# The last two weight blocks of two output projections taken for one half of the rows and then for the other

## The diff under test

In `wo` and in `b_w_out` the last two units (2 and 3 of the last group) are multiplied for row tile 0 first, then for row tile 1. Residual, squares, mean, power and scaling of the last group are done tile by tile. In front of the mlp, rows of one tile are transposed four column tiles at a time; column tiles 0 to 7 are modulated in four pieces of 128 columns each instead of two of 256, and the first two mlp units are multiplied for tile 0 and then for tile 1. VectorE alone scales the rows there, and splits of mlp weights are placed between those steps. At the end tile 0 is scaled by ScalarE and stored, then the halves of tile 1 are scaled by VectorE and ScalarE and stored. The same matmuls, transposes and bytes remain.

```diff
         assert count["load"] == len(LOADS)
-        for half in range(2):
-            for t, through in enumerate((final_act, final_dve)):
-                cols = slice(half * W1, (half + 1) * W1)
-                sp.wait_ge(through, half + 1)
-                sp.dma_start(out[t * P:(t + 1) * P, cols], rows3[:, t, cols]).then_inc(out_sent, 16)
+        for t, half, through, n in ((0, 0, final_act, 1), (0, 1, final_act, 2), (1, 0, final_dve, 1), (1, 1, final_act, 3)):
+            cols = slice(half * W1, (half + 1) * W1)
+            sp.wait_ge(through, n)
+            sp.dma_start(out[t * P:(t + 1) * P, cols], rows3[:, t, cols]).then_inc(out_sent, 16)
         sp.wait_ge(out_sent, 64)
...
             pool.tensor_tensor(rstd_o, mean_o, neghalf[:, 0:1], ALU.pow).then_inc(rstd_ready, 1)
-        def root(n, width, i=None, per=0):
+        def root(n, width, i=None, per=0, first=0):
             pool.wait_ge(mean_ready, plus(n + 1, per, i))
-            pool.tensor_tensor(rstd[:, 0:width], mean[:, 0:width], neghalf[:, 0:width], ALU.pow).then_inc(rstd_ready, 1)
+            at = slice(first, first + width)
+            pool.tensor_tensor(rstd[:, at], mean[:, at], neghalf[:, 0:width], ALU.pow).then_inc(rstd_ready, 1)
         root(RMS["rows"], 4)
...
         pool.dma_start(res3, a["x"].rearrange("(t p) n -> p t n", p=P)).then_inc(x_in, 16)
-        root(RMS["mlp"], 2)
+        for t in range(T):
+            root(RMS["mlp"] + t, 1, first=t)
         pool.wait_ge(xt_ready, BUILD["hidden"])
...
         pool.dma_start(fin_w, a["final_norm_w"].partition_broadcast(P)).then_inc(fin_in, 16)
-        root(RMS["final"], 2)
+        for t in range(T):
+            root(RMS["final"] + t, 1, first=t)
     @block.scalar
...
             split(u0 + 4 * i + 5, 1)
-        def squares(n, group, junk):
-            act.wait_ge(acc_freed, group + 1)
+        def squares(n, group, junk, tiles=range(T)):
             cols = slice(n * NW, (n + 1) * NW)
-            for t in range(T):
+            for t in tiles:
+                if len(tiles) == 1 and t == 0:
+                    act.wait_ge(first_rows_added, 1 if group < GROUP["mlp"] else 2)
+                else:
+                    act.wait_ge(acc_freed, group + 1)
                 act.activation(junk[:, t, cols], res3[:, t, cols], ACT.Square, accum_out=sq_part[:, t, n:n + 1])\
                    .then_inc(sumsq_ready, 1)
+        def build_rows(g, t, k, dst):
+            act.wait_ge(turned, BUILD["mlp"] + g + 1)
+            if g >= 2:
+                act.wait_ge(xt_ready, BUILD["mlp"] + g - 1)
+            for n in range(4):
+                on = slice(n * P, (n + 1) * P)
+                ins = act.activation(mtmp[:, g % 2, on], turn[:, g % 2, on], ACT.Identity, scale=scale_x[:, k + n:k + n + 1],
+                                     bias=shift_x[:, k + n:k + n + 1])
+            link(ins)
+            act.activation(dst[:, k:k + 4, t * P:(t + 1) * P], v3(mtmp[:, g % 2, :], P), ACT.Copy).then_inc(hi_rounded, 1)
         for n in range(4):
...
                 build_mix(3)
-            split(UNIT["wo"] + 4 * n + 3, 3)
-            squares(n, GROUP["wo"] + n, rows3)
-        act.wait_ge(rstd_ready, RMS["mlp"] + 1)
-        for n in range(4):
-            cols = slice(n * NW, (n + 1) * NW)
-            act.activation(rows3[:, 0, cols], res3[:, 0, cols], ACT.Copy, scale=rstd[:, 0:1]).then_inc(normed_act, 1)
-        for g in range(8):
+            split(UNIT["wo"] + 4 * n + 3, 3 if n < 3 else 1)
+            if n < 3:
+                squares(n, GROUP["wo"] + n, rows3)
+        u0 = 2 * UNIT["mlp"]
+        squares(3, GROUP["wo"] + 3, rows3, (0,))
+        split_halves(u0, 2)
+        build_rows(0, 0, 0, xhi)
+        split_halves(u0 + 2, 1)
+        squares(3, GROUP["wo"] + 3, rows3, (1,))
+        build_rows(1, 0, 4, xhi)
+        split_halves(u0 + 3, 1)
+        build_rows(2, 1, 0, xhi)
+        build_rows(3, 1, 4, xhi)
+        for g in range(4, 8):
             build(BUILD["mlp"] + g, 2 * g, xhi, lambda k: scale_x[:, k:k + 1], lambda k: shift_x[:, k:k + 1])
...
                 squares(OUT_DONE[i - 1], GROUP["b_out"] + OUT_DONE[i - 1], fin_junk)
-        squares(3, GROUP["b_out"] + 3, fin_junk)
-        act.wait_ge(rstd_ready, RMS["final"] + 1)
-        act.wait_ge(weighted, 1)
-        for half in range(2):
-            part = rows3[:, 0, half * W1:(half + 1) * W1]
-            act.activation(part, part, ACT.Copy, scale=rstd[:, 0:1]).then_inc(final_act, 1)
+        for t in range(T):
+            squares(3, GROUP["b_out"] + 3, fin_junk, (t,))
+            act.wait_ge(rstd_ready, RMS["final"] + t + 1)
+            act.wait_ge(weighted, t + 1)
+            for half in range(t, 2):
+                part = rows3[:, t, half * W1:(half + 1) * W1]
+                act.activation(part, part, ACT.Copy, scale=rstd[:, t:t + 1]).then_inc(final_act, 1)
     @block.vector
...
             dve.tensor_copy(cvec, sc).then_inc(modw_ready, 1)
-        def mean_of_blocks(sums, eps):
+        def mean_of_blocks(t, sums, eps):
             dve.wait_ge(sumsq_ready, sums)
-            link(dve.tensor_reduce(mean[:, 0:T], sq_part, AX.X, ALU.add))
-            dve.tensor_scalar(mean[:, 0:T], mean[:, 0:T], 1.0 / D, eps, ALU.mult, ALU.add).then_inc(mean_ready, 1)
+            link(dve.tensor_reduce(mean[:, t:t + 1], sq_part[:, t:t + 1], AX.X, ALU.add))
+            dve.tensor_scalar(mean[:, t:t + 1], mean[:, t:t + 1], 1.0 / D, eps, ALU.mult, ALU.add).then_inc(mean_ready, 1)
         dve.wait_ge(silu_exp, 1)
...
                 build_mix(3)
-            split_halves(2 * (u0 + 3), 5 if n < 3 else 4)
+            split_halves(2 * (u0 + 3), 5 if n < 3 else 2)
             if n == 0:
...
             dve.wait_ge(modcol_taken, 1 + CONDITIONS1 + 12)
-            group_done(u0 + 3)
             cols = slice(n * NW, (n + 1) * NW)
-            link(dve.tensor_tensor(gated_out, banks(n), bc(ga_b[:, cols].unsqueeze(1), [P, T, NW]), ALU.mult))
-            dve.tensor_tensor(res3[:, :, cols], res3[:, :, cols], gated_out, ALU.add).then_inc(acc_freed, 1)
             if n < 3:
+                group_done(u0 + 3)
+                link(dve.tensor_tensor(gated_out, banks(n), bc(ga_b[:, cols].unsqueeze(1), [P, T, NW]), ALU.mult))
+                dve.tensor_tensor(res3[:, :, cols], res3[:, :, cols], gated_out, ALU.add).then_inc(acc_freed, 1)
                 split_halves(2 * (u0 + 5) + 1, 1)
-        mean_of_blocks(4 + 4 * T, EPS1)
-        dve.wait_ge(rstd_ready, RMS["mlp"] + 1)
+        def add_rows(t):
+            link(dve.tensor_tensor(gated_out[:, t, :], banks(3)[:, t, :], ga_b[:, cols], ALU.mult))
+            return dve.tensor_tensor(res3[:, t, cols], res3[:, t, cols], gated_out[:, t, :], ALU.add)
+        def norm_rows(t, n):
+            part = slice(n * NW, (n + 1) * NW)
+            dve.wait_ge(rstd_ready, RMS["mlp"] + t + 1)
+            dve.tensor_scalar(rows3[:, t, part], res3[:, t, part], rstd[:, t:t + 1], None, ALU.mult).then_inc(normed, 1)
+        def build_rows(g, t, k):
+            tok = slice(t * P, (t + 1) * P)
+            dve.wait_ge(hi_rounded, BUILD["mlp"] + g + 1)
+            dve.tensor_tensor(xlo[:, k:k + 4, tok], v3(mtmp[:, g % 2, :], P), xhi[:, k:k + 4, tok].bitcast(F32), ALU.subtract)\
+               .then_inc(xt_ready, 1)
+        dve.wait_ge(first_rows_done, 1)
+        add_rows(0).then_inc(first_rows_added, 1)
+        mean_of_blocks(0, 4 + 4 * T - 1, EPS1)
+        split_halves(2 * UNIT["mlp"], 1)
         for n in range(4):
-            cols = slice(n * NW, (n + 1) * NW)
-            dve.tensor_scalar(rows3[:, 1, cols], res3[:, 1, cols], rstd[:, 1:2], None, ALU.mult).then_inc(normed, 1)
-        split(UNIT["mlp"] + 1, 1)
-        for g in range(8):
+            norm_rows(0, n)
+        group_done(UNIT["wo"] + 15)
+        add_rows(1).then_inc(acc_freed, 1)
+        build_rows(0, 0, 0)
+        split_halves(2 * UNIT["mlp"] + 1, 1)
+        mean_of_blocks(1, 4 + 4 * T, EPS1)
+        split_halves(2 * UNIT["mlp"] + 2, 1)
+        norm_rows(1, 0)
+        build_rows(1, 0, 4)
+        norm_rows(1, 1)
+        split_halves(2 * UNIT["mlp"] + 3, 1)
+        build_rows(2, 1, 0)
+        norm_rows(1, 2)
+        build_rows(3, 1, 4)
+        norm_rows(1, 3)
+        for g in range(4, 8):
             build(BUILD["mlp"] + g, 2 * g, xhi, xlo, shift=True)
...
                     split_halves(first + 9 + at["halves"] * q, 1)
-        def add_output(name, n):
-            part = res3[:, :, n * NW:(n + 1) * NW]
-            dve.tensor_tensor(part, banks(GROUP[name] + n), part, ALU.add).then_inc(acc_freed, 1)
+        def add_output(name, n, tiles=slice(0, T)):
+            part = res3[:, tiles, n * NW:(n + 1) * NW]
+            return dve.tensor_tensor(part, banks(GROUP[name] + n)[:, tiles], part, ALU.add)
         dve.wait_ge(masks_in, 16)
...
             split(UNIT["b_out"] + i + 2, 1)
-            if i in OUT_DONE:
+            if i in OUT_DONE and i < 15:
                 n = OUT_DONE[i]
```

(85 more changed lines are left out.)

## The program it belongs to

```python
def rmsnorm(x, w):
    xf = x.astype(jnp.float32)
    y = xf * lax.rsqrt(jnp.mean(xf * xf, axis=-1, keepdims=True) + EPS)
    return (y * w.astype(jnp.float32)).astype(x.dtype)

def modulate(x, w, shift, scale):
    return rmsnorm(x, w) * (1 + scale) + shift
...
        mix = token_mixer(q, k_all, v_all, p[..., P_OFF:G_OFF], p[..., G_OFF:], lam, lam_init,
                          subln_w[l], pool_w[l], pool_scale[l], w_a_up[l], w_b_up[l], w_o[l])
        x = x + ga * mix
        x = x + gm * sq_relu_mlp(modulate(x, norm_mlp_w[l], sm, cm), w_ff1[l], w_ff2[l])
...
    return (o * jax.nn.silu(z)) @ w_out
...
        x = x + out.astype(x.dtype)
    return rmsnorm_2(x, final_norm_w)
```

## Where the time went without the edit

| | us |
|---|---|
| median of three executions (lowest, highest) | 2432.7 (2429.71, 2436.46) |
| the profiled execution, its own time | 2430.11 |
| its span in the profile | 2428.3 |
| TensorE busy | 2337.6 (96%) |
| VectorE, ScalarE, GpSimd busy | 1414.1, 1076.9, 65.1 |
| TensorE in 838 to 851 us (last units of `wo`) | 12.95 of 13.00 busy, 58 matmuls, granted clock 1.00 |
| TensorE in 851 to 857 us | 0.03 of 6.00 busy, granted clock 0.90 |
| TensorE in 857 to 863.5 us | 3.77 of 6.50 busy, granted clock 0.50 |
| longest single TensorE wait on another engine's work there | 6.0, for the scaled rows |

### Profiler output for the unedited kernel

How to read it: one execution, slowest core, us unless ns; L and a number is a source line. 1 busy time by engine, 2 the same in 40 slices (tenths; PEclk the granted TensorE clock), 3 DMA queues, 4 the chain that set the end, 5 groups by cost and what they waited for, 6 DMA issues and landing times.

```text
span 2428.3 us, 30999 instructions
## 1 busy us (share of the span) xinstructions
PE 2337.6 (96%) x12248; PEld 1866.9 (77%) x12248; DVE 1414.1 (58%) x2096; ACT 1076.9 (44%) x1597; POOL 65.1 (3%) x88
## 2 busy tenths in 40 slices
PE   4999999999999989999999999999999999999998
PEld 2777786776667877877878888778888887788976
DVE  2344455666555556666655555564577545568864
ACT  3443324444433453343344444454555454456643
POOL 2000000111000000000000000000000000000000
PEclk9999999999999999999999999999999999999999
DMA  9755645677788646576575555555433565433233
GB/s 320 248 201 181 213 151 191 239 246 258 280 298 295 194 161 233 202 248 227 198 243 181 187 190 190 173 173 178 170 122 122 191 226 192 142 121 103 88 132 111
DMA packets 234708, 474.85 MB, mean 196 GB/s; under 512 B 7624, under 2 KB 10032, under 8 KB 233312
## 3 DMA queue, kind: packets, MB, share of 16 engines
q1 hardware_dynamic: 230736, 456.16, 54.9%
q0 software_dynamic: 3536, 16.94, 2.1%
q10 hardware_dynamic: 320, 0.13, 0.0%
HBM read 471.10 MB, written 2.10 MB: 195 GB/s over the span
## 4 chain that ended last, share of the span: by engine, by line
PE 82%; DVE 6%; issue 5%; DMA 5%; ACT 2%; SPq 0%; DVEq 0%; ACTq 0%; POOL 0%; POOLq 0%
PE acc L1656 21%; PE acc L1658 21%; PE acc L1657 21%; DMA raw<-in_w_mod 3%; PE acc L2038 2%; PE acc L2040 2%; PE acc L2041 2%; DMA raw<-in_w_ff 2%; DVE qkv L1312 1%; PE aux L1681 1%; PE acc L2082 1%; PE acc L1681 1%; PE turn L2096 1%; DVE wlo L1003 1%; PE aux L2116 1%
## 5 line engine op out<-in xcount | busy, mean ns | idle before, releaser
L1003 DVE TENSOR_TENSOR wlo<-raw,whi 128x1024 fp32r<-128x1024 f32 x674 | 818.9, 1225 | 796.8 <-ACT whi L553 786.1
L553 ACT ACTIVATE whi<-raw 128x1024 fp32r<-128x1024 f32 x674 | 709.1, 1059 | 1003.3 <-PE acc L1658 867.6
L1656 PE MATMUL acc<-whi,xhi 128*128 128x512 f32 x1536 | 614.1, 400 | 11.0 <-DVE wlo L1003 5.4
L1658 PE MATMUL acc<-whi,xlo 128*128 128x512 f32 x1536 | 602.0, 392 | 0.0
L1657 PE MATMUL acc<-wlo,xhi 128*128 128x512 f32 x1536 | 601.8, 392 | 0.0
L1656 PEld LDWEIGHTS acc<-whi,xhi 128*128 128x128 f32 x1536 | 290.5, 189 | 104.7 <-issue 33.4
L1658 PEld LDWEIGHTS acc<-whi,xlo 128*128 128x128 f32 x1536 | 290.2, 189 | 62.4
L1657 PEld LDWEIGHTS acc<-wlo,xhi 128*128 128x128 f32 x1536 | 290.6, 189 | 58.0 <-issue 0.2
L1656 PE MATMUL acc<-whi,hhi 128*128 128x512 f32 x512 | 202.9, 396 | 10.2 <-DVE wlo L1003 8.2
L1658 PE MATMUL acc<-whi,hlo 128*128 128x512 f32 x512 | 199.4, 390 | 0.0
L1657 PE MATMUL acc<-wlo,hhi 128*128 128x512 f32 x512 | 199.4, 389 | 0.0
(11 more groups left out here) (319 smaller groups left out, 2380.0 us busy)
## 6 DMA issues: line engine op xcount, KB each, us to landing
raw<-in_w_ff SPq DMA_DIRECT2D x128, 1024.0 KB, 5.2
raw<-in_w_mod SPq DMA_DIRECT2D x96, 1024.0 KB, 7.7
raw<-in_w_in SPq DMA_DIRECT2D x64, 1024.0 KB, 5.7
raw<-in_b_w_in SPq DMA_DIRECT2D x45, 1024.0 KB, 5.0
raw<-in_a_w_in SPq DMA_DIRECT2D x36, 1024.0 KB, 4.9
raw<-in_w_o SPq DMA_DIRECT2D x16, 1024.0 KB, 5.2
raw<-in_a_w_out SPq DMA_DIRECT2D x16, 1024.0 KB, 5.2
raw<-in_b_w_out SPq DMA_DIRECT2D x16, 1024.0 KB, 5.0
```

Of the source, the lines that this page charges most:

```text
L553: act.activation(whi[:, k % 2, on], raw[:, n % 4, on], ACT.Copy).then_inc(hi_ready, 1)
L1003: dve.tensor_tensor(wlo[:, k % 2, on], raw[:, LOAD_OF_UNIT[k] % 4, on], whi[:, k % 2, on].bitcast(F32), ALU.subtract)\
L1656: pe.matmul(bank, hi[:, tile(kt), tok], w_hi, start=kt == k_first, stop=False, skip_group_check=True)
L1658: mm = pe.matmul(bank, lo[:, tile(kt), tok], w_hi, start=False, stop=kt == k_first + UK * k_units - 1, skip_group_check=True)
```

## Timing with the edit

Change in run time: -0.17%.

| | before | after |
|---|---|---|
| median, us (lowest, highest), 18 executions each | 2429.78 (2425.7, 2436.46) | 2425.86 (2421.7, 2430.81) |
| ratio | | 0.9983, 95% interval 0.9976 to 0.9990 |
| the profiled execution, its own time / span, us | 2430.11 / 2428.3 | 2421.7 / 2419.9 |

The change wins 3.9 us, 0.17%.

What follows compares the result with a forecast made beforehand. The prediction took TensorE (96% busy) to bound the kernel. About 5 us kept at the boundary and 3.4 us at the end sum to 8.4 us of 2432.7, so 2424.3 us, between 2419 and 2430.

Steps and rivals of the forecast that it cites:

- The change can win only between `wo` and the mlp and behind the last matmul: Whole kernel: TensorE is 96% busy, so gains come only where it waits, before the mlp and after the last matmul.
- The first mlp matmul about 8.5 us sooner, from a head start of 5.4 us: Between `wo` and mlp: row tile 0 released 24 matmuls (5.4 us) earlier, first mlp matmul at about 855 us.
- The wait for the third unit, about 4 us: At the mlp's third unit: split only after the last build, so TensorE waits about 4 us, until near 873.5.
- What this leaves of the boundary, 5 us: Between `wo` and mlp: of the 8.5 us earlier start, about 5 us is kept after the third unit's wait.
- The end, 3.4 us: After the last matmul: last scaling ends about 2420.2, then 1 MB of stores takes 2.6 us; about 3.4 us kept.
- The strongest way to the other side: Mlp's second and third unit: builds and delayed splits hold TensorE some 10 us, giving 2434 us; within 0.3% had 0.34.

## Afterwards

### Why the prediction came near, and where it was wrong

The prediction was 2424.3 us, a gain of 8.4 us, 5 of it between the output projection `wo` and the mlp (the boundary) and 3.4 at the end of the kernel. Measured were 2425.86 against 2429.78 us, a gain of 3.9 us (ratio 0.9983, 0.9976 to 0.9990). **The main cause of the outcome: the end gives nearly the whole gain, and the boundary, which starts the mlp 9 us sooner, keeps under 2 of them, above all because TensorE then waits 4.07 us for the split of the third weight unit and runs at half clock behind that wait.** (A weight unit is a block of 512 by 512 weights; ScalarE and VectorE split it into high and low parts, and TensorE then takes 24 matmuls for it. A build is one of eight steps in which the two engines modulate and round transposed rows for these matmuls.) With the change at the end alone the kernel took 2425.83 us (0.9981 of before), with the change at the boundary alone 2429.34 us (0.9995), and with the whole change and the third unit split ahead of the last two builds 2422.74 us (0.9965).

**The change can win only between `wo` and the mlp and behind the last matmul: right.** The stretch between the two, from the first mlp relu to the last matmul, did not get shorter: it took 1527.05 us, before 1526.35.

**The first mlp matmul about 8.5 us sooner, from a head start of 5.4 us: right.** It came 3.86 us after the start of the last `wo` matmul instead of 12.91, 9.05 us sooner. With the order of the last two projection units put back and all tile-wise steps kept, it came at 9.47 us and the kernel took 2432.7 us: the head start is what pays, and the finer steps alone do not. (That kernel has the new end too, which alone gives 4.3 us.)

**The wait for the third unit, about 4 us: right.** ScalarE and VectorE had the split behind all eight builds. The last transposes of the changed kernel start at 866.35 us, VectorE's first split of that unit at 869.64, and TensorE at 871.01, after 4.07 us without a matmul. The Trainium skill says in "PSUM — Partial Sum Buffer", section "Engine vs sequencer instructions", that the queues of ScalarE and VectorE are strict FIFO. The trace agrees: with the two halves of the split moved three and two builds forward in that order, and no work left out, the third unit started with no wait, and the stretch up to the first relu shrank from 37.27 to 31.63 us.

**What this leaves of the boundary, 5 us: wrong, it is 1.7 at the first relu, and 1.1 behind two later waits.** Two steps failed, and a third loss was not foreseen.
- *The start of the third unit before was misread.* The prediction took the matmul at 878.86 us for its first. The second unit begins at 871.95, behind the last transposes of 871.59, and has 24 matmuls 0.227 us apart, so the third begins at 877.50. That is 26.94 us after the last `wo` matmul; in the changed kernel it is 23.53 (871.01 - 847.48). Up to there 3.4 us are won, not 5.4; 1.4 of the difference is the misreading (878.86 - 877.50).
- *A second fall of the clock was left out.* The prediction let the third unit run at full pace behind its wait. It ran at a granted clock of 0.50 from 871.9 to 875.2 us, with matmuls 0.43 us apart instead of 0.23. From the third unit's first matmul to the relu it took 13.74 us (884.75 - 871.01), before 12.05 (889.55 - 877.50): 1.7 us lost. In the kernel with the early split this fall is gone together with the wait.
- *The start of the mlp was treated as the end of the matter.* Some 50 us into it TensorE waits twice for weight splits, 1.03 and 0.82 us where the kernel before waits 0.80 and 0.45. All four profiled kernels with the new boundary wait 1.76 to 1.85 us there, the two with the old one 1.25 and 1.16. The second of these splits itself waits for weights from DMA. Why the waits are longer stays open.

So of the 9.05 us won at the start, 4.07 went to the wait, 1.57 to slower first units (871.01 - 851.34 less the wait is 15.60 us, before 14.03: more transposes between the matmuls and two more matmuls at the low clock), and 1.69 to the second fall; 1.7 are left (38.99 to 37.27 us from the last `wo` matmul to the relu). Another profile of the old boundary, in the kernel with the end changed alone, has 38.36 us for that stretch, so the 1.7 is known to some 0.6 us. Less the 0.6 us of the later waits, 1.1 us are kept; the time of the boundary alone says 1.2 us (0.9995, interval 0.9986 to 1.0004), and by it even no gain is possible.

**The end, 3.4 us: right mechanism, sized too low, it is 4.3.** The prediction's own terms (6.1 us to the last scaling becoming 3.9, and 5.2 us of stores becoming 2.6) add up to 4.8; the 3.4 did not follow from them. Measured: from the end of the last matmul to the end of ScalarE's last scaling 6.06 us became 3.67 (2415.86 - 2412.19), and from there to the end of the span 5.95 became 4.04. So the chain gave 2.4, and the stores 1.9 instead of 2.6: the first store of before was issued at 2421.34 us, 1.0 us ahead of that point, the first store of the second burst of after at 2415.57, only 0.3 us ahead of it.

**What the sum leaves.** 1.7 and 4.3 are 6.0 us, the two parts alone 1.2 and 4.6 by their ratios; the interval of the whole is 2.4 to 5.8 us. The rest of the kernel, from the relu to the last matmul, took 0.7 us longer in the profile of the changed kernel (0.6 of it in the two later waits), so 5.3 us are seen there. The spans of the two profiles differ by 8.4 us, but 3.1 of these arose before the last matmul of `wo` (850.56 against 847.48), where nothing was changed; that they match the forecast is chance. The predicted time came near the median by luck in part: the kernel before measured 2429.78 us in the comparison, not 2432.7, which hid 2.9 us of the missing gain.

**The strongest way to the other side,** the builds and splits holding TensorE for some 10 us more, did not happen: the losses up to the first relu were 7.3 us (4.07 + 1.57 + 1.69). But that is most of the 9.05 us won at the start: without the head start the changed kernel is no faster than before (0.07% slower, interval -0.02% to 0.16%), in spite of the 4.3 us of its end.

### What to carry to other kernels

Starting an engine sooner wins only what its next inputs allow: follow the chain to the second and third unit of work and look where the splits or copies that feed them stand in the other engines' order. When an engine is let go early, take the feeding step out from behind the work that it need not wait for; here that was worth another 5.6 us of the stretch and 3.1 us of the median. A short wait of TensorE can cost more than itself, as here 1.7 us of half-clock matmuls behind one of 4.07 us. And in a trace of equal rows the first matmul of a unit is found by counting the matmuls from the last start that is certain (24 to a unit here), not by eye.

### What the runs showed of the hardware that was not expected

Behind a pause of TensorE of 2.1 to 4.1 us its clock may fall to 0.50 (1.2 GHz), for 3.3 us and more; the matmuls then start 0.43 us apart, those at 1.00 0.23. The Trainium skill gives, in "TensorE: Matmul & The Clock Gate", section "Wait — 56ns, not 53.3ns?", 426.7 ns for 512 columns at the low clock and 215.7 ns at the high one; the first agrees, the second is 5% under the 0.227 us of these fp32r matmuls.

The fall does not begin at a fixed point of the pause. The columns of the windows below are: us; length, then busy time of TensorE, weight loads, VectorE, ScalarE and GpSimd, then the granted clock, DMA share and GB/s. Ahead of the third mlp unit the changed kernel's clock still reads 1.00 through the whole pause of 4.07 us and is at 0.50 from 871.90 us, 0.9 us behind the first matmul (871.01). In the kernel with the order of `wo` put back, the same pause of 4.07 us has the clock at 0.50 in its last 1.4 us (877.70 to 879.10), and the low stretch lasts to 884.3.

Nor does each pause bring a fall. The kernels are the same at about 183 us and at about 2016 us, and stand there for nearly the same time in each profile. At 183 us the clock fell in the kernel before, but not in the changed one (the pause and the window behind it, before first, then after):

```profile
182.71 1.37 PE L1681 MATMUL aux<-raw,cflat 128*32 128x512 f32 x8 [2.11 <-DMA raw<-in_w_mod]
...
183.40:186.70 3.30, 3.30 (x10) 2.17 (x7) 0.00 (x0) 0.60 (x1) 0.00 (x0) 0.50 1.03 341
```

```profile
182.75 1.07 PE L1757 MATMUL aux<-raw,cflat 128*32 128x512 f32 x8 [2.21 <-DMA raw<-in_w_mod]
...
183.40:186.70 3.30, 3.30 (x17) 2.46 (x14) 0.00 (x0) 0.60 (x1) 0.00 (x0) 1.00 0.99 348
```

At 2016 us the changed kernel's clock did not fall behind 2.72 us of pause, and behind the same 2.72 us in the kernel with the early split it did (pause and window, changed kernel first):

```profile
2016.97 0.47 PE L1723 MATMUL acc<-whi,xhi 128*128 128x512 f32 x1 [2.72 <-issue]
...
2017.00:2020.00 3.00, 3.00 (x13) 2.49 (x14) 2.42 (x14) 0.00 (x0) 0.00 (x0) 1.00 0.74 219
```

```profile
2015.33 0.47 PE L1731 MATMUL acc<-whi,xhi 128*128 128x512 f32 x1 [2.72 <-issue]
...
2016.70:2019.90 3.20, 3.20 (x9) 2.46 (x8) 1.12 (x7) 0.09 (x1) 0.00 (x0) 0.50 0.85 310
```

What such a fall costs can be read from the stretch between the first relu and the last matmul, among the kernels with the new boundary: 1526.87 and 1527.05 us with no fall in it, 1528.24 us with one (the boundary changed alone), and 1530.24 us with two (the third unit split earlier). So one costs 1.2 to 1.7 us, about a third of the whole measured gain or more. The kernel before also had one at 183 us and one at 371 us that the changed kernel's profile lacks, and they go with the 3.1 us by which its `wo` ended later. One profile of each kernel is therefore a poor measure of a change of this size. Whether a change makes these falls more or less frequent elsewhere stays open.
